# One wait for a whole chunk of low parts ahead of an output projection, in place of one wait for each slice

### What is the reference?

```python
def even_layer(x, g_pre, g_post, w_in, q_a_norm, w_uq, kv_a_norm, w_ukv, w_out):
    h = rms_norm(x, g_pre)
    proj = jnp.einsum('btd,de->bte', h, w_in)
    ...   # eight heads of dilated window attention -> out_a, eight latent heads -> out_b
    y = jnp.concatenate([out_a, out_b], axis=-1) * jax.nn.silu(gate)
    y = jnp.einsum('bte,ed->btd', y, w_out)
    return x + rms_norm(y, g_post)

def odd_layer(x, g_pre, g_post, w_in, q_norm, k_norm, w_out):
    ...   # sixteen heads of grouped-query attention -> o
    y = jnp.einsum('bte,ed->btd', o * jax.nn.silu(gate), w_out)
    return x + rms_norm(y, g_post)
```

### What was edited?

TensorE's wait for the low parts is taken out of the loop over the eight slices. In its place stands one wait ahead of the first product of each chunk, for all eight low parts of that chunk.

```diff
         def product(j, t, last):
 
             n = j * KT + t
+            if t == 0:
+                pe.wait_ge(x_lo, (j + 1) * KT)
             if n == 0:
                 pe.wait_ge(m_done, unit0[NH])
             if n == 2:
...
             wait_count(pe, y_sq, n - NB + 1)
             for k in range(KT):
-                if t == 0:
-                    pe.wait_ge(x_lo, j * KT + k + 1)
                 ks = slice(k * P, (k + 1) * P)
                 x_hi_k, x_lo_k = xh(j, k), XL[j][:, k, :]
```

### What does the profiler show before the change?

One profiled execution on the slowest core, in us unless ns is written; L12 is line 12 of the kernel. 1 busy time (PEld: TensorE's weight loads), 2 busy tenths in 40 slices (PEclk: granted clock), 3 DMA queues, 4 the chain that ended last, 5 costly groups with the idle time before them and its releaser, 6 DMA issues.

```text
span 2121.7 us, 25158 instructions
## 1 busy us (share of the span) xinstructions
PE 2045.0 (96%) x9334; PEld 1629.9 (77%) x9334; DVE 1290.0 (61%) x1922; ACT 1123.1 (53%) x1420; POOL 951.9 (45%) x477
## 2 busy tenths in 40 slices
PE   7999998999999999999997999999999999998997
PEld 5878886788888877777885777887777777775785
DVE  6232145325787667684668677524578877888554
ACT  7142234335666666665455444333577777777431
POOL 1222234334555565556001666523467667666501
PEclk9999999999999999999998999999999999999999
DMA  5133478527555554545335232261323333333434
GB/s 189 46 128 131 150 258 310 144 72 152 121 120 111 123 127 92 115 137 182 103 110 180 85 118 101 100 191 65 83 59 81 72 82 70 82 82 110 167 106 157
DMA packets 167578, 260.29 MB, mean 123 GB/s; under 512 B 75472, under 2 KB 84304, under 8 KB 167456
## 3 DMA queue, kind: packets, MB, share of 16 engines
q1 hardware_dynamic: 167456, 258.68, 42.5%
HBM read 160.72 MB, written 97.91 MB: 122 GB/s over the span
## 4 chain that ended last, share of the span: by engine, by line
PE 86%; DVE 8%; ACT 2%; issue 2%; DMA 1%; POOL 1%; SPq 0%; DVEq 0%; ACTq 0%
PE SA L1855 11%; PE OP L1899 9%; PE OP L481 5%; PE SA L481 5%; PE SM L1954 5%; PE OP L1006 5%; PE SA L1954 5%; PE SM L1781 5%; PE SA L1006 4%; PE OP L1906 4%; PE OS L481 3%; PE OS L1899 2%; PE OS L1006 2%; PE OS L1954 2%; PE SM L1777 2%
## 5 line engine op out<-in xcount | busy, mean ns | idle before, releaser
L2303 POOL TENSOR_TENSOR c_PL<-c_PF,c_PH 128x1024 fp32r<-128x1024 f32 x128 | 309.0, 2419 | 152.9 <-ACT c_PH L2031 81.7
L2303 POOL TENSOR_TENSOR ab_PL<-ab_PF,ab_PH 128x1024 fp32r<-128x1024 f32 (+3 forms) x128 | 266.5, 2085 | 190.3 <-ACT ab_PH L2031 130.7
L2028 ACT ACTIVATE ab_PF<-SA 128x1024 f32<-128x1024 f32 (+3 forms) x160 | 143.6, 897 | 159.9 <-PE SA L1816 86.8
L2108 DVE TENSOR_REDUCE c_MH<-SM 128x1 f32<-128x512 f32 x256 | 171.9, 687 | 76.7 <-PE SM L1781 76.2
L2028 ACT ACTIVATE c_PF<-SA 128x1024 f32<-128x1024 f32 x160 | 164.4, 1027 | 94.0 <-PE SA L1855 93.6
L402 POOL TENSOR_TENSOR e_wl<-e_raw,e_wh 128x1024 fp32r<-128x1024 f32 (+1 forms) x31 | 73.6, 2374 | 200.6 <-ACT e_wh L547 200.6
L2031 ACT ACTIVATE c_PH<-c_PF 128x1024 fp32r<-128x1024 f32 x128 | 135.8, 1061 | 4.1
L1855 PE MATMUL SA<-c_Q,c_KA 128*128 128x512 f32 x320 | 129.4, 404 | 8.7 <-ACT c_PF L2028 8.7
L1781 PE MATMUL SM<-c_KA,c_Q 128*128 128x512 f32 x320 | 127.3, 399 | 4.6 <-DVE c_MH L2108 3.2
L1855 PE MATMUL SA<-c_Q,c_KB 72*128 72x512 f32 x320 | 128.3, 401 | 0.0
L2099 DVE CUSTOM_DVE_ANT_0 ab_BS<-SM,ab_Bhi 128x512 f32<-128x512 f32 (+1 forms) x192 | 85.8, 464 | 62.6 <-PE SM L1777 62.4
(11 more groups left out here) (490 smaller groups left out, 6002.6 us busy)
## 6 DMA issues: line engine op xcount, KB each, us to landing
c_Q<-qC_hi SPq DMA_DIRECT2D x32, 384.0 KB, 4.9
e_raw<-in_w_tiles SPq DMA_DIRECT2D x20, 512.0 KB, 4.0
n_raw<-in_w_tiles SPq DMA_DIRECT2D x18, 512.0 KB, 3.7
e_XF<-in_xT SPq DMA_DIRECT2D x12, 512.0 KB, 10.3
silu_gate<-e_ta SPq DMA_DIRECT2D x24, 256.0 KB, 2.0
ab_Q<-qA_hi SPq DMA_DIRECT2D x16, 384.0 KB, 5.3
ab_G<-silu_gate SPq DMA_DIRECT2D x24, 256.0 KB, 3.2
ab_res<-in_xT SPq DMA_DIRECT2D x24, 256.0 KB, 2.9
```

The lines of the kernel that those rows point to most:

```text
L2028: nc.scalar.activation(used(PF[p], h, s), used(SA, h, s), ACT.Exp).then_inc(e_done, 1)
L2108: nc.vector.reduce_max(dst, src, axis=AX_X).then_inc(m_done, 1)
L2303: nc.gpsimd.tensor_tensor(used(PL[p], h, s), used(PF[p], h, s), used(PH[p], h, s).bitcast(F32), ALU.subtract).then_inc(p_lo[0], 1)
```

### What were the times without the change?

| what | value |
|---|---|
| time, median of 3 runs | 2123.5 us (2117.22 to 2124.28) |
| the profiled execution's own time | 2123.5 us |
| its span | 2121.7 us |
| granted TensorE clock, mean | 0.984 |
| TensorE busy (matmul) | 2045.0 us, 96% |
| VectorE busy | 1290.0 us, 61% |
| ScalarE busy | 1123.1 us, 53% |
| GpSimd busy | 951.9 us, 45% |
| TensorE's share of the chain that ended last | 86% |

### What was expected?

TensorE was taken to bound both output projections, with every new wait on the chain: 3.0 + 2.95 + 2.7 + 2.2 = 10.9 us more. The forecast was 2134.5 us, range 2128.5 to 2138.5.

### Did it help?

Run time went up by 0.52%.

The changed kernel takes 2133.55 us (median of six executions, 2131.43 to 2134.92) where the kernel before takes 2122.72 us in the same measurement: a ratio of 1.0052, 95% interval 1.004 to 1.0063; the medians lie 10.8 us apart. The profiled execution, not one of the six, took 2130.51 us with a span of 2128.7 us; its busy times are those of before (TensorE 2046.5 us, VectorE 1289.6 us, ScalarE 1122.4 us, GpSimd 950.7 us), and the granted TensorE clock is 0.985. TensorE's share of the chain that ended last fell from 86% to 82%, and VectorE's rose from 8% to 9%.

A forecast was written before the change was run, and what follows sets the result against it.

The forecast's parts named there:

- The bound: Both output projections: TensorE bounds them, matmul follows matmul, so all the new waits, 10.9 us, lie on the chain.
- The first chunk: Ahead of its first product: TensorE waits for the last low part, 3.0 us in layer ab, 2.95 us in c.
- The second chunk: Ahead of its first product: TensorE waits for the last two low parts, about 2.7 and 2.2 us.
- That the two stops add up: First and second chunk: the second waits don't vanish through the first delay, since the last head's value product slips too.
- The strongest counter: Second chunk: vector work catches up while TensorE stands, leaving 6 us, for 2129.5 us; chance within 0.3%: 0.12.
- The third chunk: Its low parts are done before its product starts, so nothing is added.

### Why was the prediction right?

**The main cause.** TensorE is stopped four times, 3.06, 2.30, 3.26 and 1.96 us, ahead of the first product of the first and of the second chunk in either layer, because it now waits there for the eighth low part, which before was needed only some 4.8 us into that product. These 10.6 us account for the 10.8 us by which the medians differ (2133.55 against 2122.72). Four runs bear this out: with the wait gathered for the first chunk alone the kernel took 6.9 us more than before, for the second chunk alone 3.7 us more; with two waits for four low parts each, 0.5 us more, within noise; and with the same gathered wait but the attention's last value product put ahead of the first product, 1.9 us more.

**The bound.** The prediction took both output projections to be bound by TensorE, so that every stop there goes to the end in full. It does, as far as the intervals tell: with the wait gathered for the first or for the second chunk alone, the traces show stops of 6.1 and 4.8 us and the medians lie 6.9 and 3.7 us above the kernel before, so nothing is seen to be given back later.

**The first chunk.** It put these stops at 3.0 and 2.95 us, from the start of the first weight load and the end of the last low part in the trace of before (even and odd layer). They measured 3.06 and 3.26 us; where the 0.3 us of the odd layer come from stays open. The page on profiles of the Trainium skill, "Perfetto Trace Analysis", section "Optimization Strategy", says to look for gaps on the engine in question and for the instruction whose semaphore ends them. The trace of the changed kernel bears that out, with its four gaps; in the trace of before there was no gap to find at this place, and the stop had to be read from two times on different engines.

**The second chunk.** It put these at 2.7 and 2.2 us; they measured 2.30 and 1.96. The sizes were a little off because that chunk hangs on a transfer, whose length the prediction took over from the trace of before. The vector work of the chunk begins when the last head's output has been stored and loaded again: 13.9 and 13.4 us after TensorE left that head in the kernel before (even and odd layer), 13.4 and 13.0 us in the changed one. In the run with the gathered wait for the second chunk alone it was 14.4 and 12.6 us, 1.0 us more and 0.5 us less than in the changed kernel, and the stops, 3.30 and 1.50 us, are longer and shorter by just that. In the sum, 10.9 us forecast and 10.6 us of stops, the misses of the first and the second chunk partly cancel. The chain of the changed kernel goes through it:

```profile
987.38 0.47 PE OP L1906 x2
987.87 1.04 ACT ab_RZ L1995
988.93 1.07 ACT ab_RZ L1997
990.02 1.23 DVE ab_OB L2166
991.31 2.96 DMA att_out<-ab_OB
994.34 6.86 DMA ab_XF<-att_out
1001.23 0.71 DVE ab_XF L2145
```

**That the two stops add up.** The prediction said that the first doesn't hide the second, because the second chunk's vector work hangs on the last head, whose value product follows the delayed product and slips with it. With that value product put ahead of the first product, the dependence shows from the other side: the head leaves sooner, VectorE begins the second chunk 14.2 us after the first product's start in place of 20.5 us, and the second stop is gone. The strongest counter, that VectorE catches up while TensorE stands so that only 6 us remain, did not come about. VectorE's first work on the reloaded data, in the kernel before (first) and in the changed one (second):

```profile
1001.43 1.30 DVE L2145 TENSOR_TENSOR ab_XF<-ab_XF,ab_G 128x512 f32<-128x512 f32 x2 [10.49 <-DMA ab_XF<-att_out]
```

```profile
1001.23 1.29 DVE L2145 TENSOR_TENSOR ab_XF<-ab_XF,ab_G 128x512 f32<-128x512 f32 x2 [9.99 <-DMA ab_XF<-att_out]
```

From there to the end of the last low part 26.5 us pass in both, to 1027.95 and to 1027.73, and as much in the odd layer.

**The third chunk.** No stop was forecast there, and none shows.

### What carries over to other kernels?

A wait that is gathered from a loop and put ahead of it costs the time between the first use and the arrival of the last operand, even where the trace before shows no idle time: what is to be read is the slack of each wait, not its number. Where one engine bounds the stage, such a stop goes to the end in full; two waits in place of eight kept nearly all of the overlap here, so it pays to place a gathered wait no earlier than the pace of the producer allows. Independent work put ahead of the wait, as the value product here, fills part of it and can also start the next chain sooner.

### What did the runs show of the hardware?

In one trace the granted clock fell behind a stop of TensorE, and the stop cost more than its length. In the run where the first chunk alone had the gathered wait, the first product of the odd layer, behind a stop of 3.00 us, took 7.35 us where the next one took 5.44:

```profile
1976.86 7.35 PE SM L1956 x24
...
1985.58 5.44 PE SM L1956 x24
```

The timeline of that run shows its matmuls 0.43 us apart instead of 0.23:

```profile
1978.02 0.63 PE L1956 MATMUL SM<-c_XH,c_WH 128*128 128x512 f32 x1
1978.44 0.63 PE L1956 MATMUL SM<-c_XL,c_WH 128*128 128x512 f32 x1
1978.87 0.63 PE L1956 MATMUL SM<-c_XH,c_WL 128*128 128x512 f32 x1
```

and the windows view has a granted clock (the number behind the busy times) of 0.53 there, first, where the changed kernel, behind a stop of 3.26 us, has 1.00 in the same stretch, second:

```profile
1977.00:1980.00 3.00, 3.00 (x8) 2.37 (x9) 0.00 (x0) 0.00 (x0) 3.00 (x2) 0.53 0.02 5
```

```profile
1977.00:1980.00 3.00, 2.48 (x11) 2.03 (x12) 0.47 (x1) 0.27 (x1) 3.00 (x2) 1.00 0.02 5
```

The clock fell to the lower of its two levels, 1.2 GHz (0.50 from 1978 to 1980 us), behind one stop and not behind a slightly longer one. That cost 7.35 - 5.78 = 1.6 us, as the same product of the changed kernel took 5.78 us behind its stop at full clock:

```profile
1977.52 5.78 PE SM L1954 x24
```

The Trainium skill, page "TensorE: Matmul & The Clock Gate", section "Wait — 56ns, not 53.3ns?", gives 426.7 ns from start to start for 512 columns at that level; the 0.43 us of the trace agree. Of ten stops of over 1 us in the traces of four kernels, it is the only one behind which the clock fell; why it fell there isn't shown, and each run leaves one profile.

The mean granted clock also differs from one execution of a kernel to the next, and the time goes with it. Of 29 executions of the kernel before, the two at 0.988 took 2116.7 and 2117.2 us, the four at 0.983 2122.8 to 2125.7 us. That spread is nearly as large as the effect measured here, so two medians compare well only where their executions have like clocks. The run with the wait gathered for the second chunk alone and the run with the value product put ahead were both profiled at 0.987. Their executions at 0.987 and 0.988 took on average 5.0 us (three) and 3.7 us (five) more than those of the kernel before (six), close to the 4.8 and 3.8 us of waits in their traces, where the medians of all executions give 3.7 and 1.9 us. Ten executions of the changed kernel, at 0.983 to 0.985, took on average 10.4 us more than the twenty of the kernel before at these clocks, where its trace has 10.6 us of stops.
